# One-hot weight tiles read back eight at a time into two places, and 72 expert tiles kept instead of 68

**Profile.** How to read it: one execution, slowest core, us unless ns; L and a number is a source line. 1 busy time by engine, 2 the same in 40 slices (tenths; PEclk the granted TensorE clock), 3 DMA queues, 4 the chain that set the end, 5 groups by cost and what they waited for, 6 DMA issues and landing times.

```text
span 2725.9 us, 31782 instructions
## 1 busy us (share of the span) xinstructions
PE 2568.7 (94%) x12199; PEld 2159.2 (79%) x12199; DVE 1852.9 (68%) x3384; ACT 982.4 (36%) x1328; POOL 602.1 (22%) x436
## 2 busy tenths in 40 slices
PE   3996989999999999999999999999989978999997
PEld 2884779889999888888888887888877644788886
DVE  6798579878996888888888887554243636544433
ACT  2323233225774333333333335323233533333221
POOL 1400235553000444444433321000010001100000
PEclk9998999999999999999999999999999988999999
DMA  6442424796666999999999992222223210323221
GB/s 248 162 151 94 136 92 139 149 174 209 223 227 246 318 332 328 332 332 329 335 384 380 379 362 100 98 95 93 101 91 108 82 35 17 100 93 99 98 97 47
DMA packets 190342, 505.34 MB, mean 185 GB/s; under 512 B 17616, under 2 KB 84816, under 8 KB 188528
## 3 DMA queue, kind: packets, MB, share of 16 engines
q1 hardware_dynamic: 127008, 304.46, 33.3%
q0 software_dynamic: 40576, 144.07, 16.4%
q10 hardware_dynamic: 22608, 54.79, 5.5%
HBM read 457.37 MB, written 45.88 MB: 185 GB/s over the span
## 4 chain that ended last, share of the span: by engine, by line
PE 84%; DVE 8%; ACT 2%; issue 2%; ACTq 1%; DMA 1%; POOL 1%; SPq 0%; DVEq 0%; POOLq 0%
PE bank L336 26%; PE bank L338 25%; PE bank L337 25%; PE bank L496 3%; DVE conv L1139 3%; ACTq L791 1%; PE bank L593 1%; PE bank L617 1%; DVE w_lo L1064 1%; DVE ada_acc L1052 1%; ACT w_hi L674 1%; PE bank L433 1%; PE bank L601 1%; DMA x<-x_dram 1%; POOL sq_sum L1567 0%
## 5 line engine op out<-in xcount | busy, mean ns | idle before, releaser
L336 PE MATMUL bank<-h_hi,w_hi 128*128 128x512 f32 (+1 forms) x2336 | 879.5, 377 | 33.7 <-DVE h_lo L1106 14.8
L337 PE MATMUL bank<-h_lo,w_hi 128*128 128x512 f32 (+1 forms) x2336 | 861.0, 369 | 0.0
L338 PE MATMUL bank<-h_hi,w_lo 128*128 128x512 f32 (+1 forms) x2336 | 860.9, 369 | 0.0
L1064 DVE TENSOR_TENSOR w_lo<-raw,w_hi 128x1024 fp32r<-128x1024 f32 x423 | 524.7, 1242 | 462.8 <-ACT w_hi L674 459.6
L674 ACT CAST w_hi<-raw 128x1024 fp32r<-128x1024 f32 x480 | 502.8, 1049 | 643.2 <-PE bank L338 573.5
L336 PEld LDWEIGHTS bank<-h_hi,w_hi 128*128 128x128 f32 x2336 | 443.9, 190 | 97.9 <-issue 28.7
L337 PEld LDWEIGHTS bank<-h_lo,w_hi 128*128 128x128 f32 x2336 | 443.6, 190 | 54.8 <-issue 2.5
L338 PEld LDWEIGHTS bank<-h_hi,w_lo 128*128 128x128 f32 x2336 | 442.9, 190 | 53.8
L336 PE MATMUL bank<-w_hi,act_hi 128*128 128x512 f32 x768 | 304.5, 396 | 6.8 <-DVE act_lo L1335 6.2
L338 PE MATMUL bank<-w_hi,act_lo 128*128 128x512 f32 x768 | 300.2, 391 | 0.0
L337 PE MATMUL bank<-w_lo,act_hi 128*128 128x512 f32 x768 | 299.8, 390 | 0.0
(11 more groups left out here) (233 smaller groups left out, 2775.0 us busy)
## 6 DMA issues: line engine op xcount, KB each, us to landing
raw<-expert_u_dram SPq DMA_DIRECT2D x128, 512.0 KB, 5.5
raw<-expert_v_dram SPq DMA_DIRECT2D x128, 512.0 KB, 7.9
raw<-ffn_gate_up_dram SPq DMA_DIRECT2D x88, 512.0 KB, 3.3
raw<-w_in_dram SPq DMA_DIRECT2D x52, 512.0 KB, 3.6
raw<-ada_w_dram SPq DMA_DIRECT2D x48, 512.0 KB, 4.3
g_scratch<-stage ACTq DMA_DIRECT2D x12, 2048.0 KB, 7.6
g_tile<-g_scratch SPq DMA_DIRECT2D x32, 768.0 KB, 12.5
raw<-ffn_down_dram SPq DMA_DIRECT2D x44, 512.0 KB, 3.3
```

What stands on the lines that cost most here:

```text
L336: te.matmul(out, a_hi, b_hi, start=start, stop=False)
L337: te.matmul(out, a_hi, b_lo, start=False, stop=False)
L338: te.matmul(out, a_lo, b_hi, start=False, stop=stop).then_inc(sm["blocks"], 1)
L1064: ve.tensor_tensor(w_lo[:, k % SPLIT_SLOTS, :], raw[:, i % RAW_SLOTS, :], w_hi[:, k % SPLIT_SLOTS, :].bitcast(F32), ALU.subtract).then_inc ...
```

**Old kernel.**

| what | value |
|---|---|
| time, median of 3 runs | 2729.53 us (2727.65 to 2730.23) |
| profiled execution, its own time | 2727.71 us |
| profiled execution, span | 2725.9 us |
| TensorE busy over the span | 2568.7 us (94%) |
| VectorE busy over the span | 1852.9 us (68%) |
| mixed stretch, 1150 to 1200 us: TensorE busy, VectorE busy, memory traffic | 49.88 us, 41.15 us, 334 GB/s |
| kept stretch, 1400 to 1450 us: TensorE busy, VectorE busy, memory traffic | 50.00 us, 43.37 us, 384 GB/s |
| last gathered row in y_tok starts | 1639.6 us |
| `g_tile` loads | 32, of 768 KB each, median 12.5 us from issue to landing |
| weight slab loads, expert_u and expert_v | 256, of 512 KB each, median 5.5 and 7.9 us |

**Computes.**

```python
def chunk_fn(hc):
    q = (hc @ w_query).reshape(PEER_CHUNK, PEER_HEADS, PEER_KEY_DIM)
    ...
    top_s, pos = lax.top_k(cand, PEER_TOPK)
    experts = jnp.take_along_axis(cand_idx, pos, axis=-1)
    gate = jax.nn.softmax(top_s.astype(jnp.float32), axis=-1).astype(hc.dtype)
    u = jnp.take(expert_u, experts, axis=0)
    act = jax.nn.gelu(jnp.einsum('chkd,cd->chk', u, hc))
    v = jnp.take(expert_v, experts, axis=0)
    return jnp.einsum('chk,chkd->cd', gate * act, v)
```

**Modification.** The one-hot weight tiles are read back in 16 loads of eight tiles into two places, where it was 32 loads of four tiles into three places. The contiguous piece of each load is eight tiles times 32 tokens of four bytes, 1024 bytes, where it was 512. `KEPT_BACK` goes from 68 to 72, so four more ups are done before the mixed stretch, the mixed stretch has 56 downs instead of 60 and the kept stretch 72 instead of 68, and four more gelu tiles go out to memory and back. In the kept stretch 1.27 gathered rows are done per tile instead of 1.2.

```diff
-KEPT_BACK = 68
+KEPT_BACK = 72
...
-G_TILES = 4
-G_SLOTS = 3
+G_TILES = 8
+G_SLOTS = 2
...
     rows_at, e, due = [], 0, 0.0
     for i in range(EXPERT_TILES):
-        due += 3.0 if tile_order[i] >= KEPT_BACK and i >= 1 else 1.2
+        due += 3.0 if tile_order[i] >= KEPT_BACK and i >= 1 else 1.27
         n = min(int(due), 2 * SLOTS)
         rows_at.append(list(range(e, n)))
         e = n
```

**Outcome.** New time over old: 0.9969, so close to no change.

The kernel with the change takes 2722.74 us (median of 8 runs, 2715.86 to 2724.34), the kernel before 2729.45 us (8 runs). The medians are 6.7 us apart. The ratio, which is formed from all 16 runs and not from the two medians, is 0.9969, interval 0.9959 to 0.9979: 8.5 us less (5.7 to 11.2). The profiled execution took 2723.12 us, span 2721.3 us.

What follows compares the result with a forecast made beforehand. TensorE was taken to bound the kernel wherever the change acts. Wait and clock at the entry (3.7 + 1.7 - 0.6 = 4.8 us) plus 1 us for four ups gave 5.8 us, 2723.7 us; predicted 2723.8 us, range 2721 to 2729.

Steps and rivals of the forecast that it cites:

- A weight slab behind the first one-hot loads makes the wait: Entry of the mixed stretch: a slab queued behind three one-hot loads took 8.44 us, and TensorE waited 3.7 us.
- About 0.6 us of wait stays, the clock gives 1.7 us: Entry of the mixed stretch: 3.7 us of wait plus 1.7 us of lowered clock, less 0.6 us remaining, saves 4.8 us.
- four ups done ahead of the entry instead of in the mixed stretch save 1 us: An up costs some 4.35 us in the mixed stretch and 4.1 done ahead, so four moved ups give 1 us.
- The sum, 5.8 us less: Whole kernel: 4.8 us from wait and clock plus 1 us from four ups, 5.8 us saved, giving 2723.7 us.
- The chance of 43 in 100: Whole kernel: chance 0.43 of a time within 0.2% of the kernel before, against 0.5 for faster by over 0.2%.
- VectorE's busy time in the kept stretch rises by under 1 us in 50: Kept stretch: VectorE's 43.4 of 50 us rises by under 1 us with 1.27 rows, at no cost.
- Larger pieces relieve the DMA engines but earn nothing: Kept stretch: larger pieces should relieve the DMA engines, but TensorE doesn't wait for them there, so nothing is earned.
- The bursts of 1.5 MB: Kept stretch: bursts delay slabs, rows or gelus 1.5 us at nine groups, 13 us, 2737 us; slower by over 0.2%: 0.07.

**Why the prediction was right or wrong.**

The main cause was the forecast one. The kernel before lost 3.7 us waiting for the first gated activation at the entry of the mixed stretch, and 1.6 us more because TensorE's clock fell behind that wait (the first down took 5.8 us instead of 4.2). Four ups moved ahead of the entry cover the wait down to 0.4 us and keep the clock at 1.00. That is 3.3 + 1.6 = 4.9 us of the 6.8 us by which the expert layer got shorter; the medians of the timed runs are 6.7 us apart, and their ratio gives 8.5 us (5.7 to 11.2). That the loads queued ahead of a weight slab make the wait is shown without moving any up: with two one-hot loads issued behind the next two weight slabs instead of ahead of them, the wait fell to the same 0.4 us, and from the last one-hot matmul to the end of the first down it took 5.1 us less. What failed is the size of the sum, in the step that covers what is gained beside the wait and the clock: it was put at 1 us, and 1.9 us were measured.

Point by point:

- *A weight slab behind the first one-hot loads makes the wait, and the clock falls behind it.* Right. With the larger loads alone (3 MB in front of the slab instead of 2.3 MB) the wait grew to 5.5 us and the kernel took 2.5 us more (0 to 4.9).
- *About 0.6 us of wait stays, the clock gives 1.7 us.* It was 0.4 and 1.6 us.
- *Beside these, four ups done ahead of the entry instead of in the mixed stretch save 1 us, and nothing else is saved.* This step failed: the layer saved 1.9 us beside the wait and the clock. The 1 us for the ups agrees with the trace, but by luck. It rests on an up of 4.35 us, said to follow from 503 us for 60 downs of 4.08 us and 58 ups; these numbers give 4.45 us. The 4.08 us is a misreading: 277.7 us for 68 kept downs ended at a row where the chain of waits leaves TensorE (1651.28 us), while the last matmul of the last down started at 1655.2 us, so a kept down costs 4.14 us. Read directly, an up takes 4.35 and a down 4.18 us in the mixed stretch, an up ahead of the entry 4.15 us and a kept down 4.14 us; so each up and down taken out of the mixed stretch saves 0.24 us, four of them 1.0 us. The other 0.9 us had no term. They are spread: 0.2 us in the wait at the entry of the kept stretch (1.97 to 1.76 us), 0.4 us over the ups and downs of the mixed stretch and 0.3 us over the kept downs, some thousandths of a us each. Their cause stays open.
- *The sum, 5.8 us less, in a range of 2721 to 2729 us.* The sum was too small. The ratio puts the kernel at 2721.0 us (0.9969 of 2729.45 us), the very edge of that range. What lies between the 6.8 us of the layer and the 8.5 us of the ratio no row explains; it is within the interval. The profile doesn't have it: behind the layer its rest took 3.1 us longer than before, at a granted clock of 0.88 instead of 0.91 in the attention of the second block, where two kernels with 76 kept tiles had 0.92. The chance of 43 in 100 for a time within 0.2% of the kernel before was too high for a gain whose main terms each stood in a row.
- *VectorE's busy time in the kept stretch rises by under 1 us in 50.* Right: from 43.4 to 44.1 us between 1400 and 1450 us.
- *Larger pieces relieve the DMA engines but earn nothing where TensorE doesn't wait for them.* Right for the change: with 72 kept tiles the layer took 803.5 us with small loads and 803.9 us with large ones. But the margin was small. With 76 kept tiles and small loads a slab took 26.7 us to land and about 6 us were lost; with large loads the same kernel was 6.2 us shorter in that layer and the fastest of all, 11.2 us below the kernel before (7.6 to 14.5).
- *The bursts of 1.5 MB delay what stands behind them (2737 us).* This rival did not come. The longest landing of a slab in the kept stretch went from 14.8 to 18.8 us, but the kept tiles did that: with 72 of them and small loads it was 20.4 us, and the median 13.4 us against 12.2 us with large loads. The large loads alone took the median from 10.9 to 9.1 us and only the longest landing from 14.8 to 16.4 us. TensorE waited for none.

The Trainium skill, DMA: Bandwidth & Descriptors, section Specifications, gives 512 bytes as the least transfer for line rate. By that rule pieces of 1024 bytes in place of 512 would bring nothing. The runs here differ: with 76 kept tiles 385 GB/s passed with the one and 396 GB/s with the other, in the same stretch; the loads were then also twice as large, and no run tells the two apart.

The same page, section Anatomy of one DMA, says that a wait on a semaphore is kept by the sequencer that issues, not by the DMA engines. The trace agrees: SyncE itself stood 27.6 us, and the weight slabs of its program with it.

**What to carry to other kernels.**

Look at where two stretches meet: a load that feeds the next matmul can stand in one queue behind loads that nobody needs yet, and the row to find it by is a DMA in the chain of waits just ahead of an idle TensorE. Work that needs nothing new, moved ahead of such a seam, covers the wait; it pays once, and more of it brings little (6.8 us for the first four ups, 1.4 us for the next four). Then ask what the moved work costs elsewhere: here the kept tiles raise what memory must deliver, and the load size that earned nothing at 72 kept tiles was what made 76 pay.

**What the runs showed of the hardware.**

A wait of about 2 us at the entry of the kept stretch left the granted clock at 1.00 in the kernel before and after, and was followed by 0.66 over 5 us in the kernel with the other queue order, which does the same work there. The waits of 3.7, 5.5 and 2.9 us were each followed by matmuls every 0.43 us, the lower of the two levels (1.2 GHz, with 2.4 GHz at 0.23 us), for 3.4, 5.1 and 5.5 us. The Trainium skill, TensorE: Matmul & The Clock Gate, Part 1, says that the clock has only these two states and that the same kernel can show a different number of slow matmuls from run to run. The rows agree with the first (0.43 and 0.23 us between matmuls); the second no run here shows, since each kernel was profiled once.

A DMA issue of SyncE is short when little is under way in its queue and long when much is: 0.33 us for most slabs, but 4.58 us for the one behind the two large loads, and 16.36 us for four in the kernel whose kept stretch asked for more than it got:

```profile
855.68 4.58 SPq L1681 DMA_DIRECT2D raw<-expert_u_dram  x1
...
864.00 0.33 SPq L1681 DMA_DIRECT2D raw<-expert_u_dram  x1
```

```profile
1487.65 16.36 SPq L1681 DMA_DIRECT2D raw<-expert_v_dram  x4
```

(The first fence is the timeline of SyncE in the kernel after, the second in that with 76 kept tiles and small pieces.) So long issues are a sign of a queue that is behind, though not of a wait of TensorE: with 76 kept tiles and large loads one issue took 11.28 us, and TensorE did not wait there.
